# Products of the sample rows in four column groups of TensorE instead of one, in a hybrid decoder layer on eight cores

## The edit

For the sample rows, the `dn` product of a block no longer takes two matmuls of 512 columns of w_down (one in each half's turn), but four of 256 columns, with the same 16-column stationary operand. The four write to PSUM partitions 0, 32, 64 and 96 onward of one bank, and so use the four groups of 32 columns of the array. The same is done with w_out (four of 256 columns for each of the 8 blocks, in one item instead of two) and with the q, k and qa parts of w_in (four of 128 columns for one of 512). The ka and gate parts stay. VectorE takes each product out in four instructions of 256 or 128 columns. The sample's two halves of `dn` become one item. The planner's durations for these items are changed as well.

```diff
+def halves(p, i):
+    return (0,) if samp(p, i) else (0, 1)
...
                 for jl in range(nj):
...
-                    m = e.matmul(ps[0:nt, :], actv[:, jl, i * 128:i * 128 + nt], wd(p, gi, jl)[:, half * 512:(half + 1) * 512], start=jl == 0, stop=jl == nj - 1)
+                    if samp(p, i):
+                        for s_ in range(4):
+                            m = e.matmul(ps[32 * s_:32 * s_ + nt, 0:256], actv[:, jl, i * 128:i * 128 + nt], wd(p, gi, jl)[:, s_ * 256:(s_ + 1) * 256], start=jl == 0, stop=jl == nj - 1)
+                    else:
+                        m = e.matmul(ps[0:nt, :], actv[:, jl, i * 128:i * 128 + nt], wd(p, gi, jl)[:, half * 512:(half + 1) * 512], start=jl == 0, stop=jl == nj - 1)
...
                 for dc in range(8):
-                    m = e.matmul(ps[0:NS, 0:n], hTs[:, dc, :], winv[:, dc, c0:c0 + n], start=dc == 0, stop=dc == 7)
+                    if n == 512:
+                        for s_ in range(4):
+                            m = e.matmul(ps[32 * s_:32 * s_ + NS, 0:128], hTs[:, dc, :], winv[:, dc, c0 + s_ * 128:c0 + (s_ + 1) * 128], start=dc == 0, stop=dc == 7)
+                    else:
+                        m = e.matmul(ps[0:NS, 0:n], hTs[:, dc, :], winv[:, dc, c0:c0 + n], start=dc == 0, stop=dc == 7)
...
             elif k == 's_wo':
-                half = it[1]
-                take(b, dve, 's_xs', half)
+                take(b, dve, 's_xs', 1)
...
                 for fc in range(8):
-                    m = e.matmul(ps[0:NS, :], yTs[:, fc, :], woutv[:, fc, half * 512:(half + 1) * 512], start=fc == 0, stop=fc == 7)
-                m.then_inc(*pe.up('s_wo', half))
+                    for s_ in range(4):
+                        m = e.matmul(ps[32 * s_:32 * s_ + NS, 0:256], yTs[:, fc, :], woutv[:, fc, s_ * 256:(s_ + 1) * 256], start=fc == 0, stop=fc == 7)
+                m.then_inc(*pe.up('s_wo', 0))
...
                 e.wait_ge(*pe.at('dn', p, gi, i, half))
-                e.scalar_tensor_tensor(xh, ps[0:rows(p, i), :], 0.5, xh, ALU.mult, ALU.add).then_inc(*dve.up('acc', p, gi, i, half))
+                if samp(p, i):
+                    for s_ in range(4):
+                        xh = xs[:, s_ * 256:(s_ + 1) * 256]
+                        w = e.scalar_tensor_tensor(xh, ps[32 * s_:32 * s_ + NS, 0:256], 0.5, xh, ALU.mult, ALU.add)
+                    w.then_inc(*dve.up('acc', p, gi, i, half))
...
-                if name == 'q':
-                    e.tensor_copy(qk_t[:, 0:512], ps[0:NS, :]).then_inc(*dve.up('s_p', 'q'))
...
+                if name in ('q', 'k', 'qa'):
+                    to = dict(q=qk_t[:, 0:512], k=qk_t[:, 512:1024], qa=qa_t)[name]
+                    for s_ in range(4):
+                        w = e.tensor_copy(to[:, s_ * 128:(s_ + 1) * 128], ps[32 * s_:32 * s_ + NS, 0:128])
+                    w.then_inc(*dve.up('s_p', name))
...
-                tt(xh, xh, psb[BANK[('s_wo', half)]][0:NS, :], ALU.add).then_inc(*dve.up('s_xs', half))
+                for s_ in (2 * half, 2 * half + 1):
+                    xh = xs[:, s_ * 256:(s_ + 1) * 256]
+                    w = tt(xh, xh, psb[BANK[('s_wo', 0)]][32 * s_:32 * s_ + NS, 0:256], ALU.add)
+                w.then_inc(*dve.up('s_xs', half))
```

The planner's durations and dependencies:

```diff
-                for h in range(2):
-                    put('PE', ('dn', p, gi, i, h), 0.22 * len(js), *[('DVE', ('u', p, j, t, gi)) for j in js for t in range(last_tile(p, i) + 1)],
+                for h in halves(p, i):
+                    put('PE', ('dn', p, gi, i, h), (0.15 if samp(p, i) else 0.22) * len(js), *[('DVE', ('u', p, j, t, gi)) for j in js for t in range(last_tile(p, i) + 1)],
...
-                    put('DVE', ('dn', p, gi, i, h), 0.8, ('PE', ('dn', p, gi, i, h)), gi and ('DVE', ('dn', p, gi - 1, i, h)), not samp(p, i) and (xq(slot(p, i)), ('xl', slot(p, i))))
+                    put('DVE', ('dn', p, gi, i, h), 1.4 if samp(p, i) else 0.8, ('PE', ('dn', p, gi, i, h)), gi and ('DVE', ('dn', p, gi - 1, i, h)), not samp(p, i) and (xq(slot(p, i)), ('xl', slot(p, i))))
...
-        ACT(2.2, ('s_hn',), dve('dn', 0, 3, 8, 0), dve('dn', 0, 3, 8, 1), act('fold', 7))
+        ACT(2.2, ('s_hn',), dve('dn', 0, 3, 8, 0), act('fold', 7))
...
-            PE(0.5 if name == 'g' else 1.75, ('s_p', name), 'DVE', act('s_hT'))
+            PE(0.5 if name == 'g' else 0.9, ('s_p', name), 'DVE', act('s_hT'))
...
+        PE(1.2, ('s_wo', 0), dve('s_xs', 1), act('fold', 15), act('s_yTs'), dve('s_yTm'), sp('xs2'))
         for half in range(2):
-            PE(1.75, ('s_wo', half), dve('s_xs', half), act('fold', 15), act('s_yTs'), dve('s_yTm'), sp('xs2'))
-            DVE(0.6, ('s_xs', half), pe('s_wo', half), sp('xs2'))
+            DVE(0.7, ('s_xs', half), pe('s_wo', 0), half and dve('s_xs', 0), sp('xs2'))
```

20 lines of the change are left out of this document (8 added, 12 removed).

## What the kernel has to compute

```python
def trunk_layer(x, p, c0, n0, m0, buf_k, buf_v):
    x = x + FFN_RES_WEIGHT * swiglu(rms_norm(x, p['ffn1_norm']), p['ffn1_w_gate'], p['ffn1_w_up'], p['ffn1_w_down'])
    h = rms_norm(x, p['mix_norm'])
    proj = h @ p['w_in']
    q_m, k_m, v_m, o_m, i_m, f_m, q_a, k_a, v_a = jnp.split(proj, proj_split_points(), axis=-1)
...
    x = x + jnp.concatenate([y_m, y_a], axis=-1) @ p['w_out']
    x = x + FFN_RES_WEIGHT * swiglu(rms_norm(x, p['ffn2_norm']), p['ffn2_w_gate'], p['ffn2_w_up'], p['ffn2_w_down'])
```

## Where the time went without the edit

| what | value |
|---|---|
| median of 3 runs | 1957.59 us (1956.55 to 1963.69) |
| the profiled execution, its own time | 1958.87 us |
| its span, on the slowest core | 1957.3 us (the cores: 1944.8 to 1957.3 us) |
| TensorE busy | 1855.2 us, 95% of the span |
| VectorE, ScalarE, GpSimd busy | 1285.0, 1058.0, 172.5 us |
| granted TensorE clock, mean, slowest core | 0.991 of 2.4 GHz |

### Its profile

The page is one execution under the profiler, slowest core; times in us unless marked ns, Lnnn a source line. Parts: engine busy times, 40 slices in busy tenths (PEclk is TensorE's granted clock), DMA queues, the critical chain, the costliest instruction groups (busy, mean ns, idle before and its releaser), DMA issues.

```text
span 1957.3 us, 44830 instructions; the slowest of 8 cores (1944.8 to 1957.3 us)
## 1 busy us (share of the span) xinstructions
PE 1855.2 (95%) x12829; PEld 1077.9 (55%) x12829; DVE 1285.0 (66%) x3238; ACT 1058.0 (54%) x2328; POOL 172.5 (9%) x270
## 2 busy tenths in 40 slices
PE   4999998998999999999999999999999999999998
PEld 3556554443345565655665655665655565555554
DVE  4442357877975777785687776677765777755444
ACT  5531146432246675765766766766755676564333
POOL 1001000000000100101110101100001000011110
PEclk9999999998998999999999999999999999999999
DMA  9855485355478653535543636642558254376554
GB/s 225 217 120 92 71 206 110 87 98 109 102 159 216 173 109 88 139 67 138 123 97 67 120 67 152 129 89 64 109 108 192 47 130 92 79 149 135 81 93 119
DMA packets 90642, 233.35 MB, mean 119 GB/s; under 512 B 8660, under 2 KB 30472, under 8 KB 89192
## 3 DMA queue, kind: packets, MB, share of 16 engines
q0 software_dynamic: 48048, 137.56, 40.1%
q1 hardware_dynamic: 42360, 92.93, 14.2%
HBM read 313.41 MB, written 45.65 MB: 183 GB/s over the span
## 4 chain that ended last, share of the span: by engine, by line
PE 74%; DVE 13%; issue 5%; ACT 4%; DMA 3%; DVEq 1%; ACTq 0%; SPq 0%; POOL 0%; POOLq 0%
PE ps L1004 19%; PE ps L987 17%; PE ps L994 16%; PE ps L956 8%; PE ps L1186 3%; PE ps L962 2%; DVE sb_xr L1653 1%; DVE sb_sg L1604 1%; DVE sb_scal L1604 1%; DVE sb_actb L1604 1%; DVE sb_scal L1867 1%; DVE ps L1604 1%; PE ps L1072 1%; DMA sb_xm<-y,sb_rowt 1%; DVE sb_mix L1604 1%
## 5 line engine op out<-in xcount | busy, mean ns | idle before, releaser
L987 PE MATMUL ps<-sb_hT,sb_ring 128*128 128x320 bf16 (+5 forms) x2640 | 472.9, 322 | 20.0 <-DVE sb_sg L1604 11.9
L994 PE MATMUL ps<-sb_hT,sb_ring 128*128 128x320 bf16 (+5 forms) x2640 | 472.6, 322 | 14.0 <-DVE sb_actb L1604 6.6
L1004 PE MATMUL ps<-sb_ring,sb_actb 128*128 128x512 bf16 (+1 forms) x1980 | 452.3, 380 | 12.5 <-DVE sb_actb L1604 9.7
L987 PEld LDWEIGHTS ps<-sb_hT,sb_ring 128*128 128x128 bf16 x2640 | 252.4, 98 | 177.9 <-issue 32.3
L994 PEld LDWEIGHTS ps<-sb_hT,sb_ring 128*128 128x128 bf16 x2640 | 252.2, 98 | 169.1 <-issue 24.9
L1338 ACT ACTIVATE sb_sg<-ps 128x320 f32<-128x320 f32 (+5 forms) x276 | 132.6, 480 | 336.4 <-PE ps L987 235.2
L1004 PEld LDWEIGHTS ps<-sb_ring,sb_actb 128*128 128x128 bf16 (+1 forms) x1980 | 186.2, 98 | 230.3 <-issue 24.3
L1653 DVE SCALAR_TENSOR_TENSOR sb_xr<-ps,sb_xr 128x512 f32<-128x512 f32 x344 | 231.1, 686 | 91.7 <-PE ps L1004 87.8
L1604 DVE TENSOR_TENSOR sb_actb<-sb_sg,ps 128x320 bf16<-128x320 f32 (+4 forms) x330 | 177.1, 537 | 136.1 <-PE ps L994 99.6
L1604 DVE TENSOR_TENSOR sb_sg<-sb_sg,ps 128x320 f32<-128x320 f32 (+5 forms) x276 | 148.3, 538 | 139.1 <-ACT sb_sg L1342 136.0
L956 PE MATMUL ps<-sb_win,sb_mix 128*128 128x512 bf16 (+1 forms) x1024 | 220.4, 361 | 2.3 <-DVE sb_mix L1604 0.8
(11 more groups left out here) (280 smaller groups left out, 2057.8 us busy)
## 6 DMA issues: line engine op xcount, KB each, us to landing
sb_ring<-wgu POOLq DMA_DIRECT2D x110, 512.0 KB, 6.9
sb_ring<-wd POOLq DMA_DIRECT2D x55, 512.0 KB, 7.0
sb_ring<-wgux POOLq DMA_DIRECT2D x44, 512.0 KB, 6.2
y<-sb_xr SPq DMA_DIRECT2D x43, 512.0 KB, 5.1
sb_mix<-win SPq DMA_DIRECT2D x8, 1426.0 KB, 14.7
sb_xr<-xin SPq DMA_DIRECT2D x22, 512.0 KB, 14.5
sb_ring<-wdx POOLq DMA_DIRECT2D x22, 512.0 KB, 7.3
x<-sb_xm SPq DMA_DIRECT2D x14, 512.0 KB, 2.7
```

Source lines behind the costliest of these rows:

```text
L987: m = e.matmul(ps[:, 0:w], wgu(p, j)[:, 0, dc, :], hTv(p)[:, dc, t0:t0 + w], start=dc == 0, stop=dc == 7)
L994: m = e.matmul(ps[:, 0:w], wgu(p, j)[:, 1, dc, :], hTv(p)[:, dc, t0:t0 + w], start=dc == 0, stop=dc == 7)
L1004: m = e.matmul(ps[0:nt, :], actv[:, jl, i * 128:i * 128 + nt], wd(p, gi, jl)[:, half * 512:(half + 1) * 512], start=jl == 0, stop=jl == nj ...
```

## On the chip

The kernel now needs 0.62% less time.

| | before | with the change |
|---|---|---|
| median of the runs shown together | 1959.28 us | 1948.73 us |
| the profiled execution, its own time | 1958.87 us | 1949.31 us |
| its span, on the slowest core | 1957.3 us | 1947.7 us |
| TensorE busy on that core | 1855.2 us | 1838.6 us |
| mean clock, over the 8 cores of the profiled execution | 0.994 | 0.990 |

The ratio is 0.9938 (95%: 0.9916 to 0.996): 0.6% faster, some 12 us. The prediction was 1942 us with 1933 to 1956: the sign and the range held, the likeliest value was 7 us too low.

The account below looks back on a forecast made before the run. TensorE was taken as the bound, busy 1855.2 of 1957.3 us. Saving 18.9 us there less 3.0 us of losses gave -15.9 us: 1943.0 from 1958.87, with the median 1.3 lower, so 1942 us, range 1933 to 1956.

Parts of the forecast that it names:

- What is removed: Sample products on TensorE: w_down 19.1 us, w_in 5.3 and w_out 3.55, together 28.0 us taken away.
- What is added: On TensorE, 76 sets of four grouped matmuls at 120 ns each, 9.1 us, so 18.9 us less than before.
- only pairs run together: Sample products on TensorE: two column groups overlap, not four; 13.8 - 3.0 us saved, 1947 us; chance 0.05.
- do not run together: Sample products on TensorE: column groups do not overlap, 4.8 us more on TensorE, 1963.6 us; chance 0.04.
- changing the column group costs: Sample matmuls on TensorE: switching column group costs like switching rows, about 107 ns per start, 1982 us; chance 0.03.
- loads ahead: Sample matmuls on TensorE: each weight load stands ahead of its matmul, 27.0 us more, 1986 us; chance 0.02.
- Weight loads: Sample products on TensorE: twice as many loads, expected to stay hidden under running matmuls, as 85 to 90 ns loads were.
- (b): At w_in: VectorE's copies (1.2 us a set) outlast the products (1.0 us); half of 2.4 us lost, 1.2.
- (a): At the program's end: four additions behind the last sample matmuls bring the end 0.9 us earlier, not 1.9; 1.0 lost.
- (c): At w_out, 1747 us: four additions stand together after the whole product, ahead of the next gate product's step; 0.8 us lost.
- 5 us either way: Allowance in the likeliest case for different waits in the new order from 284 to 1750 us.
- the order gives it back: Between passes 0 and 6: the new order gets a new hole of about 10 us, 1952 us; chance 0.10.

Follow-up runs that it names:

- samp_first: Changed kernel with the sample rows' last group of down products ahead of the last prompt chunk's; 12.8 us faster than the kernel before.
- new_serial: Changed kernel's instruction order, but sample products ungrouped as before (512 columns into one column group); 2.5 us slower than the kernel before.
- new_down: Changed kernel's order with only w_down grouped, w_in and w_out products serial; 9.7 us faster than the kernel before.
- two_groups: Changed kernel with two column groups of twice the columns in place of four; 10.3 us faster than the kernel before.
- down_only: Kernel before with only w_down grouped, the planner making its own order; +0.3 us against the kernel before.
- fill_waits: Changed kernel plus matmuls computing nothing, 8 for pass 6's last wait and 10 ahead of the sample's attention product; 9.3 us faster than the kernel before.
- fit: Changed kernel with the planner's durations set to those its trace shows, giving another order; 9.0 us faster than the kernel before.
- old_order: Grouped products of the changed kernel issued in the order of the kernel before; 6.8 us faster than the kernel before.

## Looking back

### Why the prediction was right, and where it failed

**What is removed** held: 28.0 us, the three groups of the earlier trace rows.

**What is added** was a little less than said. A block of 24 holds TensorE for 147.11 - 146.34 = 0.77 us from its first start to the next product's; that of 16 for 0.55. For w_down that is 2 x (3 x 0.77 + 0.55) = 5.7 us, for w_out 0.98, for w_in (32 and 64 matmuls) 1.55: 8.2 us, not 9.1, and 19.8 us less than before, not 18.9. The value was nearly right for a half-wrong reason: the lower bound of 112 ns from the pace of starts (28 ns each) has no meaning, since four matmuls in four groups start 3 ns apart. What bounds a quad is its columns alone. The rivals "only pairs run together", "do not run together", "changing the column group costs" and "loads ahead" are refuted by the same starts.

**Weight loads** stayed hidden. Loads of 85 to 90 ns start 3 to 4 ns apart in fours, in the shadow of the matmuls before them, though all use the array's 128 rows. The rule in the Trainium skill ("TensorE: Matmul & The Clock Gate", section "Part 3: Packing small matmuls — row/col tiling"), by which a load overlaps a running matmul only when their row groups differ, does not hold in this trace. The same section's 2.38 times for three column groups, 3.2 when scaled to four as the prediction did, is surpassed here: 433.6 ns for a block before (2 x 216.8) and 109 ns now are 4.0 times with four groups, and 3.4 times for a whole block of 24 (2.6 us and 0.77).

**VectorE**: four additions take 1.71 us for 1.6 said. At w_in the copies set the pace, as term (b) had it (start, us, what):

```profile
306.20 1.07 PE L1222 MATMUL ps<-sb_win,sb_mix 128*16 128x128 bf16 x64 [0.45 <-DVE sb_sc L1742]
307.48 2.46 DVE L1934 COPY sb_wout<-ps 16x128 f32<-16x128 f32 x8
310.92 1.18 DVE L1934 COPY sb_mix<-ps 16x128 f32<-16x128 f32 x4
312.46 0.25 PE L1141 MATMUL ps<-sb_sc,sb_mix 128*128 128x1 bf16 x4 [1.31 <-DVE sb_mix L1934]
```

8 copies take 2.46 us and 4 take 1.18. TensorE waits 1.31 us for the last of them, and this is only one of its waits in the stretch.

**The losses.** (a) had the right size in samp_first: 1.0 us between the last matmul and the last addition. (c): the additions of w_out end at 1745.28, 2.9 us behind the product's start; 2.8 was said. (b) was mis-sized: it counted half of what w_in saves as lost, 1.2 us, and all of it is, 3.7 us, in the new order and in the old one. With the quad and (b) as measured the sum would be 19.8 - 5.5 = 14.3 us. The measured work is -17.1 and -17.2, because the new order, which the sum put at nothing, gave some of it: new_serial has 0.9 us less work than before, with the additions of (a) and (c) behind their whole products already in it. So that the sum of work was within 1.3 us as it stood is in part luck, two errors against each other.

In the new order the work adds up from there. w_down saves 19.1 - 5.7 = 13.4 us and w_out 3.55 - 0.98 = 2.6: new_down should have 0.9 + 13.4 = 14.3 us less work than before and has 14.3, and the changed kernel, with nothing for w_in, 0.9 + 13.4 + 2.6 = 16.9 and has 17.1 and 17.2. For two_groups (w_down at 1.40 and 0.97 us a block, w_out at 1.83, w_in's stretch 0.8 us shorter) it is 0.9 + 8.8 + 1.7 + 0.8 = 12.2, and 12.0 were measured.

**The step that failed** is the one from work to time. The sum had no term for the clock; it stood only in the price of a single hole, and so in the rival that counts on a new one, and in the last sentence of what would show the forecast wrong. The clock took 5.3 to 5.5 us of the 17. With them the -15.9 becomes about -10.5, for -11.6 to -12.1 measured; the rest is the work that came out 1.2 to 1.3 us better than the sum. Passes show it too. Pass 6 was to end 6 us sooner after its start. From the end of w_out's product to the last matmul it took 1953.97 - 1750.68 = 203.3 us and takes 1943.31 - 1743.38 = 199.9: 3.4 us less. 22 sets of products should have given 9.54 - 2.86 = 6.7 us. What is missing is 1.7 us of the lower clock at the end and this wait, which is on all eight cores and was not there before. Some cores had one of 1.2 to 1.5 us there; the mean idle time from 1750 to 1800 us went from 0.7 to 2.0 us, and is 2.4 in new_serial, so this comes with the order:

```profile
1770.17 1.49 PE L992 MATMUL ps<-sb_hT,sb_ring 128*128 128x392 bf16 x8 [1.88 <-DVE sb_actb L1616]
```

Pass 0 came as said: from 82.6 us, behind the first group, to the last sample product it took 200.6 us and takes 194.2 (277.35 - 83.20), 6.4 us less. With the first group in it, the end came 7.4 to 8.9 us earlier on the mean of the cores, where 7 was said.

**The order** is the second thing. "5 us either way" was the right kind of doubt and too small: orders with the same or nearly the same products differ by up to 10 us (down_only and new_down). The reason against the rival "the order gives it back", that passes 0 and 6 keep their order, does not protect from it: down_only has their gain and gives it back in the middle. The order that this change got was worth next to nothing by itself (-0.9 of work), but it lets all of the saving through except that of w_in, 16.2 of 19.8 us; the old order lets through 10.1.

**What stays open**: what sets the moments at which the clock falls. The wait of 2.2 us is there in nearly the same length in all kernels, with the same products just ahead of it except in fill_waits; the fall behind it comes on 8 of the 8 cores (changed, fit, samp_first, fill_waits), 7 (old_order, down_only), 5, 3, 2, 1 or none (before). Of the 7 us of work between the two orders, 3 to 6 are found in waits between 300 and 1750 us, depending on which execution of the changed kernel one takes; the rest was not traced. No kernel grouped w_down and w_out alone; by the stretches above it should do as well as the changed one.

### What to carry to other kernels

Products with few stationary columns can go side by side in column groups, turn by turn: each set then costs the columns of one, loads and starts are hidden, and even two groups give most of it. Look at what takes the products out again: where VectorE needs longer for its copies than TensorE for the products, as at w_in, TensorE waits and nothing is won. Where a planner sets the order of the work around it, measure the part in more than one order before you call it worth something or not: the same w_down change was worth nothing in one order and 10 us in another. And count the clock: compare span x clock beside the span, since a shorter but no less broken-up program may spend more of its time at 1.2 GHz.
